# Closing a layer's expert sum halfway through its last unit

## The chip, the cores and the metric

The kernel runs on one core of a Trainium2 chip. The metric is the device time of one execution in microseconds; the lower, the better. Engines: PE is TensorE (PEld its weight loads), DVE is VectorE, ACT is ScalarE, POOL is GpSimd, SP is SyncE, whose queue issues most plain DMAs.

## What is computed

Two layers over 256 latent and 256 context tokens of width 1024. Each layer has a token mixer (latent attention in layer 0, grouped-query attention in layer 1) and then an expert retrieval: every token chooses 16 of 16384 experts for each of 8 heads, takes the dot product of itself with each chosen row of `u`, and adds up the rows of `v` with gate times gelu of that dot product as weights.

```
def chunk(args):
    tc, ec, gc = args
    a = jax.nn.gelu(jnp.einsum('td,thkd->thk', tc, u_tab[ec]), approximate=False)
    return jnp.einsum('thk,thkd->td', gc * a, v_tab[ec])

for i in range(DEPTH):
    ...
    x = x + g_a * y
    h = modulate(rmsnorm(x, p['norm_ffn']), sh_f, sc_f)
    x = x + g_f * peer_ffn(h, *p['peer'])
    ...
return rmsnorm(x, norm_out)
```

## The kernel before

The tokens stand in four chunks of 128 (two of context, two of latent tokens). The expert part runs over 48 **units**: a unit is one chunk and one head, 8 units to a chunk; units 0 to 31 are layer 0, units 32 to 47 are the latent chunks of layer 1. A unit has 16 **slots**, one for each chosen expert, in four **groups** of four. `FIRST` is 32; units 31 and 47 are each layer's last.

For each slot POOL issues an indirect gather of 128 rows of 2048 floats (1 MB: `u` row and `v` row) into one of up to 15 places of `arena`. DVE takes the dot product with `h` over the first 1024 columns (L2167, `dots`). For each group ACT applies gelu to the four dots (L1555) and writes four diagonal matrices `dg`, 128 x 64, each holding weight times identity for the two token halves (L1562); eight stand in a ring. PE then multiplies diagonal and `v` columns (L1309, `combine`): each slot takes four matmuls of 64x64 by 64x512, for two column halves `m` and two token halves `r`. Slots go in pairs, even and odd (`o`). The even slot's halves go to their own output partitions and the odd slot's to the other ones, `bank[2 * r + m][64 * (r ^ o) ...]`, so that a pair uses all four 64x64 quarters of the array and each row half has banks of its own. Each pair's last matmul raises `slots_free`, on which later gathers and ACT's ring of diagonals wait.

The sums over a chunk's 8 units stay in banks 0 to 3. The last two slots of a chunk are multiplied by `last_products` (L1282), even slot first, so that parts of the accumulators close early (`closed`). Then ACT copies the two even parts of 64 x 1024 out of the banks (`copy_accumulators`, L1876 and L1877), DVE adds the odd parts from the other partitions to them, multiplies by the gate row and adds the product to `x` (`add_output`, L2199 to L2205, which ends with `evac_done`).

Behind unit 31 the second layer begins (`second_layer`, one for each engine). ACT squares `x` of chunk 3 with a sum (L1372), DVE makes the mean (L2211), ACT the root, DVE the reciprocal, ACT the scaled rows (`z_ready`). PE transposes them (L714), ACT and DVE copy them out with shift and scale, and PE makes keys and values (L1126). PE also makes two sets of queries for chunk 2 (L1134, weights `w_q_half`), which need nothing of chunk 3; SP loads the second half of these weights when the last slots are free. First scores are L1155. Behind unit 47 ACT and DVE do the final norm, and SP stores the output.

Each engine runs its instructions in the order in which they are written, with waits on semaphores; nothing reorders the work at run time. In the profile a float32 matmul stands as two rows.

## Time and profile before

| | us |
|---|---|
| median of 3 runs | 2359.23 (2358.74 to 2362.9) |
| the profiled execution | 2362.36 |
| its span | 2360.6 |
| PE busy | 1633.6 (69%) |
| DVE busy | 1556.4 (66%) |
| ACT busy | 850.9 (36%) |
| POOL busy | 946.8 (40%) |

Busy shares are means over very different stretches. The page's line of GB/s over 40 slices of 59 us shows where the DMA engines are full and where they are not; the timeline shows, for a stretch, what each engine does and what ended its idle time (in brackets); the chain of waits follows back what ended last.

### The profile page before, as it was taken

Reading aid. Unit: us, or ns where it says so; the run is one execution under the profiler, and the core shown is the slowest. Engines: PE = TensorE matmul, PEld = TensorE weight load, DVE = VectorE, ACT = ScalarE, POOL = GpSimd, SP = SyncE. Lnnn points to the kernel's source line nnn. Section 1 sums busy time; section 2 is a strip of 40 time slices with the busy share of each in tenths; the row PEclk is TensorE's granted clock in tenths of the full one; section 3 lists DMA queues with packets and bytes.
Section 4 is the critical chain, followed back from the end, with each engine's and each line's share of the span. In section 5 each row is a group of like instructions: output and inputs, shape, how many; then the busy total and the mean of one; then the engine's idle time right before and its main releaser. Section 6 shows DMA issues by size and latency. Waiting matters only on the chain.

```text
span 2360.6 us, 27277 instructions
## 1 busy us (share of the span) xinstructions
PE 1633.6 (69%) x9141; PEld 717.0 (30%) x9141; DVE 1556.4 (66%) x3642; ACT 850.9 (36%) x2538; POOL 946.8 (40%) x840
## 2 busy tenths in 40 slices
PE   7997887768777666758555656569787765545654
PEld 3654543323333223324111211125453311111111
DVE  1226677887766667877767665554867878766654
ACT  2223444435443333443423423233423332332322
POOL 1212344444454344444544444410343644444441
PEclk8999998888988788989777876889998977777677
DMA  9997899999999999999999999982699999999996
GB/s 398 383 365 290 342 391 419 420 421 410 421 413 420 420 420 420 419 420 420 421 419 416 421 421 420 421 344 89 256 393 417 420 421 422 421 422 421 421 421 252
DMA packets 139162, 924.77 MB, mean 392 GB/s; under 512 B 17015, under 2 KB 22935, under 8 KB 32270
## 3 DMA queue, kind: packets, MB, share of 16 engines
q0 software_dynamic: 112816, 807.16, 82.9%
q1 hardware_dynamic: 26062, 115.86, 12.3%
q8 instruction: 72, 1.18, 0.2%
q14 instruction: 68, 0.56, 0.1%
q10 hardware_dynamic: 144, 0.01, 0.0%
HBM read 921.82 MB, written 1.15 MB: 391 GB/s over the span
## 4 chain that ended last, share of the span: by engine, by line
DMA 47%; PE 24%; DVE 16%; issue 5%; ACT 4%; POOL 3%; SPq 0%; POOLq 0%; DVEq 0%; ACTq 0%
DMA arena<-in_uv,small 44%; PE bank L1309 10%; DVE arena L2167 8%; PE bank L754 3%; POOL arena L693 3%; PE bank L719 2%; ACT aux L1562 2%; PE bank L151 1%; PE bank L901 1%; DMA arena<-in_ada 1%; PE bank L740 1%; DVE aux L2089 1%; PE bank L731 1%; PE bank L1185 1%; ACT small L1555 1%
## 5 line engine op out<-in xcount | busy, mean ns | idle before, releaser
L1309 PE MATMUL bank<-arena,aux 64*64 64x512 f32 x6016 | 955.1, 783 | 645.5 <-ACT aux L1562 607.0
L693 POOL DMA_INDIRECT arena<-in_uv,small x764 | 900.0, 1178 | 1204.4 <-PE bank L1309 882.2
L2167 DVE CUSTOM_DVE_ANT_0 arena<-arena,h 128x1024 f32<-128x1024 f32 x764 | 921.1, 1226 | 485.7 <-DMA arena<-in_uv,small 479.4
L1309 PEld LDWEIGHTS bank<-arena,aux 64*64 64x64 f32 x6016 | 272.4, 175 | 1275.5 <-ACT aux L1562 726.3
L1555 ACT ACTIVATE small<-small 128x4 f32<-128x4 f32 (+2 forms) x198 | 40.5, 205 | 1156.8 <-DVE small L2167 1156.7
L1546 ACT ACTIVATE aux<-small 128x64 f32<-128x64 f32 x768 | 204.3, 336 | 11.3 <-DVEq L2158 2.6
L1562 ACT ACTIVATE aux<-aux,small 128x64 f32<-128x64 f32 x768 | 204.9, 336 | 6.8 <-ACT small L1555 0.5
L754 PE MATMUL bank<-hT,aux 128*128 128x256 f32 (+1 forms) x752 | 163.7, 374 | 5.0 <-DMA aux<-in_w_query 2.7
L754 PEld LDWEIGHTS bank<-hT,aux 128*128 128x128 f32 x752 | 134.1, 197 | 48.9 <-issue 28.1
L1518 ACT ACT_TABLE_LOAD x67 | 86.0, 1283 | 1.2
L2167 DVE DVE_READ_ACCUMULATOR2_ANT small<- 128x1 f32 x768 | 63.0, 82 | 0.0
L1535 ACT ACT_TABLE_LOAD x47 | 60.3, 1283 | 0.8
L146 POOL DMA_DIRECT2D mod_rows<-aux x24 | 12.4, 522 | 118.2 <-DVE aux L1954 70.1
L151 PE MATMUL bank<-arena,aux 128*32 128x512 f32 x288 | 39.5, 661 | 15.1 <-DMA arena<-in_ada 8.7
L719 PE MATMUL bank<-arena,hT 128*128 128x384 f32 x128 | 45.7, 517 | 3.0 <-ACT hT L1415 3.0
L2087 DVE MAX8 aux<-bank 128x8 f32<-128x128 f32 x84 | 25.0, 297 | 33.3 <-PE bank L762 24.7
L740 PE MATMUL bank<-arena 128*128 128x256 f32 x192 | 44.8, 383 | 0.0
L740 PEld LDWEIGHTS bank<-arena 128*128 128x128 f32 x192 | 35.8, 190 | 10.9 <-issue 4.0
L2031 DVE TENSOR_TENSOR aux<-bank,aux 128x256 f32<-128x256 f32 x16 | 6.8, 425 | 48.3 <-ACT aux L1439 39.9
L2116 DVE TENSOR_TENSOR aux<-small 128x512 f32<-128x512 uint32 x46 | 31.8, 691 | 2.9
L2118 DVE TENSOR_TENSOR aux<-aux,small 128x512 f32<-128x512 f32 x46 | 31.9, 693 | 1.6
L719 PEld LDWEIGHTS bank<-arena,hT 128*128 128x128 f32 x128 | 25.8, 204 | 23.1 <-ACT hT L1415 4.1
(265 smaller groups left out, 1575.9 us busy)
## 6 DMA issues: line engine op xcount, KB each, us to landing
arena<-in_ada SPq DMA_DIRECT2D x36, 1024.0 KB, 10.3
aux<-in_w_query SPq DMA_DIRECT2D x43, 512.0 KB, 7.9
arena<-in_uv,small POOLq DMA_INDIRECT x764, 17.5
arena<-in_w_head SPq DMA_DIRECT2D x16, 512.0 KB, 10.1
hT<-in_ada SPq DMA_DIRECT2D x7, 1024.0 KB, 8.6
arena<-in_w_qkv SPq DMA_DIRECT2D x3, 2048.0 KB, 8.8
h<-in_ada SPq DMA_DIRECT2D x5, 1024.0 KB, 12.8
arena<-in_w_o SPq DMA_DIRECT2D x4, 1024.0 KB, 10.1
```

What stands on the lines that cost most here:

```text
L151: last = self.nc.tensor.matmul(bank[s * Q:(s + 1) * Q, :], cs[:, k, :], weights[:, 2 * s:2 * s + 2, :], start=(k == 0), stop=(k == KD - 1))
L693: nc.gpsimd.indirect_dma_start(out=slot_at(pos), out_offset=None, in_=d["uv"][unit // FIRST], in_offset=bass.IndirectOffsetOnAxis(ap=self. ...
L719: last = nc.tensor.matmul(b[:, 0:HALF], hT_at(k, c * P, P), self.w_in[half][:, k, :], start=(k == 0), stop=(k == KD - 1))
L740: last = nc.tensor.matmul(b[:, half * 256:half * 256 + 256], wq_head[:, k, half * P:half * P + P], cT[:, k, at:at + 256], start=(k == 0), ...
L754: last = nc.tensor.matmul(Q_BANK[:, side * 256 + at:side * 256 + at + width], weights[:, k, :], hT_at(k, lo, width), start=(k == 0), stop= ...
L1309: last = nc.tensor.matmul(bank[2 * r + m][out:out + 64, :], self.dg[rr, (s + o) % 8, :], slot_at(at)[rr, cols], start=first, stop=False)
L1518: nc.scalar.activation(self.warm, self.iota[:, 0:1], ACT.Gelu).then_inc(warmed, 1)
L1535: nc.scalar.activation(self.gate[:, m % 4, :], self.top, ACT.Exp, bias=self.nb, accum_out=self.es).then_inc(gate_done, 1)
L1546: last = nc.scalar.mul(self.gid[:, k, :], self.ident2, self.gate[:, m % 4, g * GRP + k:g * GRP + k + 1])
L1555: nc.scalar.activation(self.w[:, n % 2, ks], self.a[:, n % 2, ks], ACT.Gelu).then_inc(gelu_done, 1)
L1562: nc.scalar.mul(self.dg[:, s % 8, :], self.gid[:, k % GRP, :], self.w[:, n % 2, k:k + 1]).then_inc(diag_ready, 1)
L2167: last = nc.vector.tensor_tensor_reduce(out=slot_at(at)[:, 0:D], in0=slot_at(at)[:, 0:D], in1=h[:, c * D:(c + 1) * D], scale=1.0, scalar=0 ...
```

## The change

It concerns units 31 and 47 alone (`LAST`). The accumulators close after their second group instead of their fourth: the last pair of group 1 goes through `last_products`. ACT copies the even parts ahead of its third group, and DVE runs `add_output` between the first two and the last two dot products of the third group (`early`, without `evac_done`). The eight slots of groups 2 and 3 go through the new `last_half_products`: slot by slot, each token half into its own partitions of banks 6 and 7, one bank for each column half. When they are done, `add_last_half` multiplies each bank by the gate and adds it to `x`, column half by column half, with no copy through ACT; ACT squares each column half as it is ready (`half_squares`), and `z_mean` adds the two sums.

In `second_layer`, PE's queries are moved: four of the eight matmuls of the first set stand ahead of the transposes, four behind; the second set, of which two matmuls stood ahead of them, stands behind the keys and values. ACT squares the first queries behind its copies of the transposed rows, and DVE does its copies ahead of the queries' mean.

```diff
+LAST = (FIRST - 1, UNITS - 1)
+LAST_BANKS = (6, 7)
...
+        def bank_closes(n, g):
+            return g == NG // 2 - 1 if n in LAST else closes(n, g)
...
-                    query_rows(3, 0)
-                    query_rows(5, 1, range(0, 2))
-                    pe.wait_ge(ptr_copied, 3)
+                    query_rows(3, 0, range(0, 4))
                     mix_transposes(3)
-                    query_rows(5, 1, range(2, 4))
+                    query_rows(3, 0, range(4, KD))
...
-                    query_rows(5, 1, range(4, 6))
+                    query_rows(5, 1, range(0, 4))
                     turned_transposes(4)
-                    query_rows(5, 1, range(6, KD))
+                    query_rows(5, 1, range(4, KD))
...
+                def last_half_products(n, g):
+
+                    if g == NG // 2:
+                        pe.wait_ge(ptr_copied, 3) if n < FIRST else pe.wait_ge(ft_copied, 12)
+                    for k in range(g * GRP, g * GRP + GRP):
+                        s = n * TOPK + k
+                        pe.wait_ge(diag_ready, s + 1)
+                        for m in range(2):
+                            cols = slice(D + 512 * m, D + 512 * m + 512)
+                            for r in range(2):
+                                rr = slice(64 * r, 64 * r + 64)
+                                last = nc.tensor.matmul(bank[LAST_BANKS[m]][rr, :], self.dg[rr, s % 8, :], slot_at(self.place[s])[rr, cols],
+                                                        start=k == TOPK // 2, stop=k == TOPK - 1)
+                            if k == TOPK - 1 and m == 0:
+                                last.then_inc(half_summed, 1)
+                        if k % 2:
+                            last.then_inc(slots_free, 1)
...
                 def combine(n, g):
 
+                    if n in LAST and g >= NG // 2:
+                        last_half_products(n, g)
+                        return
...
-                        if half and closes(n, g):
+                        if half and bank_closes(n, g):
                             last_products(s)
...
+                def half_squares(c, e):
+
+                    for m in range(2):
+                        cols = slice(512 * m, 512 * m + 512)
+                        act.wait_ge(half_added, 2 * (e // NC) + m + 1)
+                        last = nc.scalar.activation(h[:, c * D + 512 * m:c * D + 512 * m + 512], x[:, c, cols], ACT.Square,
+                                                    accum_out=(self.half_ssq if m else ssq)[:, c:c + 1])
+                    last.then_inc(zsq_done, 1)
...
-                    copy_accumulators(NC - 1)
                     warm_sqrt()
-                    act.wait_ge(evac_done, NC)
-                    squares(3, zsq_done)
+                    half_squares(3, NC - 1)
                     z_sqrt(3)
                     z_rows(3)
+                    z_copies(3, range(0, 4))
                     raw_squares(3)
-                    z_copies(3, range(0, 4))
...
+                        if n in LAST and g == NG // 2:
+                            copy_accumulators(n // H)
...
+                def add_last_half(e):
+
+                    c = ORDER[e]
+                    for m in range(2):
+                        b, cols = bank[LAST_BANKS[m]], slice(512 * m, 512 * m + 512)
+                        dve.wait_ge(slots_free, (e + 1) * H * TOPK // 2) if m else dve.wait_ge(half_summed, e // NC + 1)
+                        link(nc.vector.tensor_tensor(b[:], b[:], self.gate_f[:, cols], ALU.mult))
+                        nc.vector.tensor_tensor(x[:, c, cols], x[:, c, cols], b[:], ALU.add).then_inc(half_added, 1)
+                    dve.wait_ge(half_added, 2 * (e // NC) + 2)
                     dve.sem_inc(evac_done, 1)
...
                             dots(n, g, (0, 1))
                             fill.run(2 * (n * NG + g))
+                            if n in LAST and g == NG // 2:
+                                add_output(n // H, *evac_stage(n // H), early=True)
                             dots(n, g, (2, 3))
```

TensorE at the end of layer 0, with line numbers of each kernel's own. A row is an instruction and how often it stands in a row; L1309 and L1282 are the products of before, L1134 the queries, L714 the transposes, L1126 keys and values, L1142 other transposes, L1155 the first scores. Before:

```order
L1309 MATMUL bank<-arena,aux 64x512 x328
L1282 MATMUL bank<-arena,aux 64x512 x8
L1134 MATMUL bank<-arena,hT 128x512 x10
L714 MATMUL bank<-ident,h 128x128 x8
L1134 MATMUL bank<-arena,hT 128x512 x2
L1126 MATMUL bank<-arena,hT 128x256 x16
L1142 MATMUL bank<-ident,aux 128x128 x4
L1134 MATMUL bank<-arena,hT 128x512 x2
L1142 MATMUL bank<-ident,h 128x128 x2
L1134 MATMUL bank<-arena,hT 128x512 x2
L1155 MATMUL bank<-arena 128x512 x2
```

The changed kernel there, where L1301 is the new product, L1140 the queries, L720 the transposes, L1132 keys and values, L1161 the first scores:

```order
L1301 MATMUL bank<-arena,aux 64x512 x32
L1140 MATMUL bank<-arena,hT 128x512 x4
L720 MATMUL bank<-ident,h 128x128 x8
L1140 MATMUL bank<-arena,hT 128x512 x4
L1132 MATMUL bank<-arena,hT 128x256 x16
L1148 MATMUL bank<-ident,aux 128x128 x4
L1140 MATMUL bank<-arena,hT 128x512 x4
L1148 MATMUL bank<-ident,h 128x128 x2
L1140 MATMUL bank<-arena,hT 128x512 x4
L1161 MATMUL bank<-arena 128x512 x2
```

Ten matmuls of queries stood ahead of the transposes, four do now; the 32 products of the last eight slots stand in one row.

VectorE at the end of the kernel: the last dot product of unit 47 (`ISA` with `gathered`, the second `ISA` reads its sum), and what came behind it. Before:

```order
L2167 ISA arena,small<-arena,h 128x1024 [waits gathered8_107]
L2167 ISA small 128x1
L2199 TENSOR_TENSOR aux<-bank,arena 64x512 [waits acc_copied_125,closed_126]
L2200 TENSOR_TENSOR aux<-bank,arena 64x512 [waits chain_122]
L2199 TENSOR_TENSOR aux<-bank,arena 64x512 [waits acc_copied_125,slots_free_115,chain_122]
L2200 TENSOR_TENSOR aux<-bank,arena 64x512 [waits chain_122]
L2204 TENSOR_TENSOR aux<-aux,arena 128x1024 [waits chain_122]
L2205 TENSOR_TENSOR x<-x,aux 128x1024 [waits chain_122]
```

The changed kernel, where L2205 is the dot product, from slot 9 to slot 11 of unit 47 (places 12, 13 and 14):

```order
L2205 ISA arena,small<-arena,h 128x1024 [waits gathered12_111]
L2205 ISA small 128x1
L2237 TENSOR_TENSOR aux<-bank,arena 64x512 [waits acc_copied_125,closed_126]
L2238 TENSOR_TENSOR aux<-bank,arena 64x512 [waits chain_122]
L2237 TENSOR_TENSOR aux<-bank,arena 64x512 [waits acc_copied_125,slots_free_115,chain_122]
L2238 TENSOR_TENSOR aux<-bank,arena 64x512 [waits chain_122]
L2242 TENSOR_TENSOR aux<-aux,arena 128x1024 [waits chain_122]
L2243 TENSOR_TENSOR x<-x,aux 128x1024 [waits chain_122]
L2205 ISA arena,small<-arena,h 128x1024 [waits gathered13_112,chain_122]
L2205 ISA small 128x1
L2205 ISA arena,small<-arena,h 128x1024 [waits gathered14_113]
```

The six adds have moved from behind slot 15 to between slots 9 and 10; layer 0's last unit has the same order.

## Rows read from the trace of the kernel before

**Rows 1.** The page, 40 equal slices of the span: DMA busy tenths and GB/s.

```profile
DMA  9997899999999999999999999982699999999996
GB/s 398 383 365 290 342 391 419 420 421 410 421 413 420 420 420 420 419 420 420 421 419 416 421 421 420 421 344 89 256 393 417 420 421 422 421 422 421 421 421 252
```

**Rows 2.** The chain of waits in time order: start us, us, what.

```profile
1577.31 8.82 DMA arena<-in_w_qkv
...
2343.94 2.54 PE bank L1282 x14
```

**Rows 3.** Timeline, end of layer 0: start us, us, engine, line, operation [idle before <-releaser].

```profile
1555.77 5.87 PE L1309 MATMUL bank<-arena,aux 64*64 64x512 f32 x32 [4.52 <-ACT aux L1562]
...
1558.60 1.23 DVE L2167 CUSTOM_DVE_ANT_0 arena<-arena,h 128x1024 f32<-128x1024 f32 x1 [1.25 <-DMA arena<-in_uv,small]
...
1563.56 1.23 DVE L2167 CUSTOM_DVE_ANT_0 arena<-arena,h 128x1024 f32<-128x1024 f32 x1 [1.25 <-DMA arena<-in_uv,small]
...
1565.71 6.02 PE L1309 MATMUL bank<-arena,aux 64*64 64x512 f32 x32 [4.07 <-ACT aux L1562]
...
1573.43 1.23 DVE L2167 CUSTOM_DVE_ANT_0 arena<-arena,h 128x1024 f32<-128x1024 f32 x1 [1.24 <-DMA arena<-in_uv,small]
...
1574.87 2.40 PE L1282 MATMUL bank<-arena,aux 64*64 64x512 f32 x16
...
1576.85 0.58 ACT L1876 COPY arena<-bank 64x512 f32<-64x512 f32 x1 [1.57 <-PE bank L1282]
...
1578.14 0.69 DVE L2199 TENSOR_TENSOR aux<-bank,arena 64x512 f32<-64x512 f32 x1 [3.48 <-ACT arena L1877]
...
1582.41 1.23 DVE L2205 TENSOR_TENSOR x<-x,aux 128x1024 f32<-128x1024 f32 x1
...
1583.72 1.06 ACT L1372 ACTIVATE h<-x 128x1024 f32<-128x1024 f32 x1 [2.96 <-DVEq L2206]
...
1586.16 1.98 PE L1134 MATMUL bank<-arena,hT 128*128 128x512 f32 x4 [0.69 <-DMA arena<-in_w_qkv]
...
1587.99 1.04 PE L714 MATMUL bank<-ident,h 128*128 128x128 f32 x8
...
1602.18 1.02 PE L1155 MATMUL bank<-arena 128*128 128x512 f32 x2
```

**Rows 4.** Stretches: length; busy us (and instructions); granted clock, DMA share, GB/s last.

```profile
1560.00:1561.00 1.00, 1.00 (x12) 0.38 (x8) 0.00 (x0) 0.00 (x0) 0.00 (x0) 0.87 0.96 401
1564.00:1565.00 1.00, 0.00 (x0) 0.00 (x0) 0.80 (x2) 0.17 (x1) 0.00 (x0) 0.50 0.28 115
...
2328.00:2329.00 1.00, 1.00 (x12) 0.34 (x8) 0.00 (x0) 0.00 (x0) 0.00 (x0) 0.87 1.01 418
...
2345.00:2346.00 1.00, 1.00 (x12) 0.17 (x4) 0.00 (x0) 0.00 (x0) 0.00 (x0) 0.83 0.00 0
...
1577.30:1602.20 24.90, 22.80 (x79) 1.00 0.97 372
```

**Rows 5.** Timeline, weight loads of one group at the full clock.

```profile
2334.14 0.15 PEld L1309 LDWEIGHTS bank<-arena,aux 64*64 64x64 f32 x4 [0.28 <-issue]
2334.57 0.15 PEld L1309 LDWEIGHTS bank<-arena,aux 64*64 64x64 f32 x4 [0.28 <-issue]
```

**Rows 6.** Timeline, end of the kernel.

```profile
2323.86 5.83 PE L1309 MATMUL bank<-arena,aux 64*64 64x512 f32 x32 [4.71 <-ACT aux L1562]
...
2333.66 3.66 PE L1309 MATMUL bank<-arena,aux 64*64 64x512 f32 x32 [3.97 <-ACT aux L1562]
...
2343.69 2.74 PE L1282 MATMUL bank<-arena,aux 64*64 64x512 f32 x16
...
2354.55 0.15 DVE L2211 TENSOR_SCALAR small<-small 128x1 f32<-128x1 f32 x1 [1.27 <-ACT h L1372]
```

**Rows 7.** Groups by line and shape over the span: busy us, mean ns | idle before.

```profile
L2071 DVE TENSOR_TENSOR x<-x,bank 128x512 f32<-128x512 f32 x12 | 8.2, 686 | 0.4
L2070 DVE TENSOR_TENSOR bank<-bank,arena 128x512 f32<-128x512 f32 x8 | 5.6, 696 | 0.3
```

More of the change, by code:

```diff
@@ L353, in trunk @@
             sem(n) for n in ("slots_free", "dots_done", "gelu_done", "gate_ready", "gid_done", "diag_ready", "acc_free"))
[L354 removed]
+        chain, warmed, part_used, acc_copied, closed, half_summed, half_added = (
+            sem(n) for n in ("chain", "warmed", "part_used", "acc_copied", "closed", "half_summed", "half_added"))
         kv_loaded, gqa_loaded, rows1_loaded = (
@@ L2190, in _, with add_output @@
                 norm_rows(1, self.mix_rows[:, 1], self.gate_f, hf_ready)
-                def add_output(e, stage, other):
+                def add_output(e, stage, other, early=False):
                     c = ORDER[e]
                     for m in range(2):
-                        dve.wait_ge(slots_free, (e + 1) * H * TOPK // 2) if m else dve.wait_ge(closed, 2 * e + 2)
+                        dve.wait_ge(slots_free, (e + 1) * H * TOPK // 2 - early * TOPK // 4) if m else dve.wait_ge(closed, 2 * e + 2)
                         dve.wait_ge(acc_copied, 4 * e + 2 * m + 2)
```

23 lines of the change are left out of this document (15 added, 8 removed).

## The prediction

> **What bounds the kernel now.** I read the 40 slices of the page first. For most of the span the DMA engines are full at 420 GB/s: the gathers of expert rows set the pace there, and nothing that the change does to engines is worth anything in those slices. Two places stand out [rows 1]: a hole of three slices between the layers (344, 89, 256 GB/s) and the last slice (252). The change works just ahead of both. Then the chain of waits: at both places it runs through the last products of a layer's last unit, and at the layer's end it goes on to a wait of TensorE for the query weights [rows 2]. Then the timeline of each end. Layer 0's last unit has its last dot product at 1573.43 and its last product ends at 1577.27; ScalarE's copies begin at 1576.85, VectorE's adds at 1578.14, `x` is whole at 1583.64, and TensorE has the next layer's first scores at 1602.18 [rows 3]. The end of the kernel has the same chain: last product over at 2346.43, the mean of the final norm at 2354.55, the span's end at 2360.6, 6.05 us later [rows 6].
>
> Between 1577.3 and 1602.2 TensorE is busy 22.80 of 24.90 us, at the full clock [rows 4]. So after layer 0 it isn't the chain through the norm that counts, but how early TensorE is done with the products and how much work it has then. That decides most of what follows.
>
> *The early sum on VectorE* stands in the program after dots 8 and 9 and ahead of dots 10 and 11 (see the order above), and VectorE runs in order. It waits for the accumulators to close, then for ScalarE's copies. Group 1's products begin at 1555.77 as before; the clock is 0.50 until about 1560.26 (0.87 in the slice from 1560) [rows 3, 4], so 4.49 us hold 2.61 passes, and the fourth pass, which closes what the copies read, ends 1.39 x 0.86 = 1.20 later, at 1561.5. Copies begin 0.26 after that in the old trace (the second pass of the closing two slots ends at 1574.87 + 2 x 0.86 = 1576.59, and ScalarE starts at 1576.85), and the first add 1.29 after the first copy; from there to `x` whole it takes 5.50 us [rows 3]. So VectorE is free again at 1561.7 + 1.29 + 5.5 = 1568.5. It had been free since 1559.83. The gather of slot 11 had landed by 1563.56 and that of slot 10 before it, so both wait; at 1.24 us each the two dots end at 1571.0 instead of 1564.79, 6.2 us late.
>
> *The products behind them.* The first product of group 2 came 0.92 us after the last dot (1564.79 to 1565.71); it now waits for one diagonal, not two, which I take as 0.27 less: 1571.65. TensorE has been idle then for some 9 us. In the old trace the clock falls to 0.50 in an idle stretch of 4 us (1564 to 1565), and a group that starts there runs at half for 4.4 to 4.5 us before it rises [rows 4, 6]. With 4.6 us at half the clock (2.67 passes) and 13.33 passes at 0.86, the 16 passes take 16.06 us and end at 1587.7. Dots 12 to 15 are all done by about 1576.1 (VectorE makes up 1.24 us a slot against gathers 2.48 apart), so nothing but TensorE's own pace counts. Before: 1577.27. That is +10.4 us. The bounds: 3.4 to 6 us at half the clock, +9.8 to +11.1.
>
> *From there to the next layer's scores.* The same matmuls remain (22.8 us), in another order. The wait for the second half of the query weights (0.69 us [rows 3]) goes away, as their use is moved behind; but four passes of queries (3.4 us) are now all that covers the chain to the transposes. That chain: second half of the sum, VectorE's product and add (0.70 + 0.69) [rows 7] after those of the first half, half a square, one more small add, then the old way to the transposes, at most 4.3 us from the square's start [rows 3]. It comes to 5 to 6.4 us behind the last product, so TensorE idles 2 to 3 us, where it idled 2.1. The shorter norm chain is thus worth nothing here: what was on the path was TensorE. Sum for the layer's end: +10.5. The late second load of query weights (it waits for the last slot's release, so it starts 10 us later and took about 9) lands near 1597; the moved matmuls need it at some 1605. It costs nothing; without that cover it would cost what it lands after 1605. ScalarE's squares of the queries, now behind the copies, have 7 us of matmuls as cover.
>
> *The end of the kernel.* Group 1 starts at 2323.86, at half the clock until about 2328.26 [rows 4, 6]. By the same steps: closed at 2329.5, adds done at 2336.5, dots 10 and 11 at 2339.0, first product at 2339.7, last at 2355.75. Before: 2346.43, so +9.3. From there it took 8.12 us to the mean; now 0.3 of latency, the first half's product and add mostly under the last pass, then 1.45 for the second half, 0.8 for half a square, 0.2 for the added small sum: 3.4. So -4.7, and the end of the kernel is +4.6.
>
> *The rest.* ScalarE's four copies (0.58 us each) now lie between two groups, when it has nothing else; the slots in the ring are released in the same steps, and no gather waits for the last unit's second half but those of the next layer, which wait for its choice of experts anyway.
>
> Sum: 10.5 + 4.6 = **+15.1 us**. The profiled execution took 2360.6 us in its span (2362.36 with what lies around it); it would be 2375.7. The median of the runs is 2359.23, some 3 us under the profiled one, which gives **2374.3**.
>
> **Rivals.**
> *The clock stays up.* TensorE works twice as long, and if it is at full clock from group 1 on, the closing comes 2.2 us sooner and the 16 passes take 13.8 us. That is 4.5 us less at each end: +6, **2365**. For it: in the old tail one group, at 2333.66, ran its four passes in 3.66 us, at the full clock [rows 6]. Against: the 9 us of idle time ahead of the late group.
> *The clock stays down.* No row shows the array half used for long. If two quarters don't raise the clock, 16 passes take 27.5 us, 11.5 more at each end: +38, **2397**. Against: in the old tail the clock rose to 0.83 in the slice from 2345, after a stretch in which part of the passes used two quarters alone [rows 4].
> *The two halves take turns.* In the old code the two row halves write to different banks (`bank[2 * r + m]`), and the closing products, two quarters at a time, ran eight matmuls in 2.40 us [rows 3]: side by side. In the new code both halves of a slot write to one bank. If they then run one after the other, it is 32 passes: 13.8 us more at each end, +43, **2402**. The Trainium skill speaks for this one: TensorEngine Tiling (Array Packing), section Restrictions and Gotchas, says that different row tiles cannot access the same PSUM bank at the same time and that software has to keep them apart. No row of the trace shows such a pair, so it neither agrees nor disagrees.
> *The early sum finds room.* This is the case that isn't slower. If VectorE had the adds done by 1562.3, between dots, dots 10 and 11 would be on time and the products would keep the gathers' pace (1.72 us a slot against 2.48). Then the last product ends at 1579.9 (full clock) to 1581.9 at the layer's end, +2.6 to +4.6, and at 2347.9 at the kernel's end, +1.5 - 4.7 = -3.2: together -0.6 to +1.4, and some 2 less if TensorE's idle time goes too: **2357 to 2361**. It needs the accumulators closed some 6 us sooner than the trace allows. In this case too the layer's end gets no faster.
>
> **How the numbers follow.** Late products with a clock that rises in between: 0.64, on its own 2368 to 2381. Clock up: 0.12. Clock down: 0.08. Taking turns: 0.05. Early sum finds room, or something like it that I don't see: 0.11. The forecast is the first, 2374. The range from 2357 to 2382 takes in the first, the second and the last; it leaves out the clock that stays down, the halves in turn and edges of the first, under 2 in 10. A difference of 0.2% (4.7 us) is about what a measurement of this kernel can tell from none: slower by more takes the first, most of the second, the third and the fourth, 0.86; within it 0.11; faster 0.03.
>
> **What would show it.** In the trace of the changed kernel: VectorE's six early adds should begin near 1563 and 2331 and end some 5.5 us later, with dots 10 and 11 back to back behind them (if they start ahead of dot 10's landing, the last rival is right). Group 2's products should start near 1571.7 and 2339.7, and the unit's products should then run without a gap to about 1588 and 2356: 16 us is my case, 14 the clock up, 27 the clock down, 30 the halves in turn, told apart by the granted clock. TensorE should be as busy as before from there to the first scores, which come near 1612.7. The mean of the final norm should come 3.4 us after the last product. I'd be wrong if the products start on time, or if the first scores come less than 24 us after the last product.

## The result

| | before | changed |
|---|---|---|
| median of 6 runs, side by side (us) | 2358.98 (2358.49 to 2363.23) | 2376.20 (2371.01 to 2377.07) |
| the profiled execution | 2362.36 | 2377.07 |
| its span | 2360.6 | 2375.3 |

By the medians the change costs 17.2 us. The ratio is 1.0066, 95% interval 1.0056 to 1.0077, which is 13 to 18 us. The forecast was 2374.3 in a range of 2357 to 2382, with a chance of 0.86 for slower; the measured median lies 1.9 us above it.

### The profile page after: what moved, and what is told of

Its sections match the earlier page's. It is cut to its first block, busy times and chain, and to the rows that moved or that the text cites. A ratio compares the mean times of both kernels' runs of the same rounds, so it can differ in the third digit from the quotient of the medians.

```text
span 2375.3 us, 27294 instructions
## 1 busy us (share of the span) xinstructions
PE 1648.4 (69%) x9141; PEld 724.9 (31%) x9141; DVE 1561.5 (66%) x3652; ACT 851.6 (36%) x2542; POOL 934.5 (39%) x840
## 3 DMA queue, kind: packets, MB, share of 16 engines
HBM read 921.82 MB, written 1.15 MB: 389 GB/s over the span
## 4 chain that ended last, share of the span: by engine, by line
DMA 45%; PE 27%; DVE 16%; issue 5%; ACT 4%; POOL 3%; SPq 0%; POOLq 0%; DVEq 0%; ACTq 0%
DMA arena<-in_uv,small 44%; PE bank L1336 10%; DVE arena L2205 7%; PE bank L760 3%; POOL arena L699 3%; PE bank L725 2%; ACT aux L1589 2%; PE bank L153 1%; PE bank L1301 1%; PE bank L907 1%; PE bank L1084 1%; PE bank L746 1%; DVE aux L2127 1%; DMA arena<-in_ada 1%; PE bank L1140 1%
## 5 line engine op out<-in xcount | busy, mean ns | idle before, releaser
L699 POOL DMA_INDIRECT arena<-in_uv,small x764 | 886.4, 1160 | 1226.6 <-PE bank L1336 892.4
L1336 PE MATMUL bank<-arena,aux 64*64 64x512 f32 x5888 | 931.9, 781 | 629.4 <-ACT aux L1589 595.3
L2205 DVE CUSTOM_DVE_ANT_0 arena<-arena,h 128x1024 f32<-128x1024 f32 x764 | 920.4, 1226 | 466.5 <-DMA arena<-in_uv,small 460.1
L1336 PEld LDWEIGHTS bank<-arena,aux 64*64 64x64 f32 x5888 | 264.6, 174 | 1242.0 <-ACT aux L1589 709.8
L2205 DVE DVE_READ_ACCUMULATOR2_ANT small<- 128x1 f32 x768 | 62.8, 82 | 0.0
L1301 PE MATMUL bank<-arena,aux 64*64 64x512 f32 x128 | 33.3, 682 | 20.0 <-ACT aux L1589 20.0
## 6 DMA issues: line engine op xcount, KB each, us to landing
arena<-in_w_head SPq DMA_DIRECT2D x16, 512.0 KB, 10.2
arena<-in_w_o SPq DMA_DIRECT2D x4, 1024.0 KB, 10.5
```

Of the source, the lines that this page charges most:

```text
L699: nc.gpsimd.indirect_dma_start(out=slot_at(pos), out_offset=None, in_=d["uv"][unit // FIRST], in_offset=bass.IndirectOffsetOnAxis(ap=self. ...
L1301: last = nc.tensor.matmul(bank[LAST_BANKS[m]][rr, :], self.dg[rr, s % 8, :], slot_at(self.place[s])[rr, cols], start=k == TOPK // 2, stop= ...
L1336: last = nc.tensor.matmul(bank[2 * r + m][out:out + 64, :], self.dg[rr, (s + o) % 8, :], slot_at(at)[rr, cols], start=first, stop=False)
L2205: last = nc.vector.tensor_tensor_reduce(out=slot_at(at)[:, 0:D], in0=slot_at(at)[:, 0:D], in1=h[:, c * D:(c + 1) * D], scale=1.0, scalar=0 ...
```

## The profile after

First the page of the changed kernel: GB/s in 40 slices of its span, and the group of the new products (busy us, mean ns of one row | idle time ahead of them and what ended it).

```profile
GB/s 399 376 364 289 364 399 420 421 419 410 421 421 419 420 419 420 419 420 420 420 418 409 421 422 421 420 273 72 272 386 407 421 421 421 421 421 421 421 421 223
...
L1301 PE MATMUL bank<-arena,aux 64*64 64x512 f32 x128 | 33.3, 682 | 20.0 <-ACT aux L1589 20.0
```

The full slices are as they were [rows 1]. The hole between the layers is deeper (273, 72, 272 against 344, 89, 256) and the last slice emptier (223 against 252): so what has grown lies at the two layer ends, as far as slices of 59 us show it. The 128 rows of the new product are busy for 33.3 us, and TensorE stood idle for 20.0 us ahead of them.

The timeline of the changed kernel at the end of layer 0 (start us, us, engine, line, operation, in brackets the idle time before and what ended it); the `DVE L2205` at 1553.53 is slot 8's dot:

```profile
1553.53 1.22 DVE L2205 CUSTOM_DVE_ANT_0 arena<-arena,h 128x1024 f32<-128x1024 f32 x1 [1.25 <-DMA arena<-in_uv,small]
...
1556.64 1.95 PE L1286 MATMUL bank<-arena,aux 64*64 64x512 f32 x16
...
1558.63 0.58 ACT L1913 COPY arena<-bank 64x512 f32<-64x512 f32 x1 [3.91 <-PE bank L1286]
...
1559.92 0.69 DVE L2237 TENSOR_TENSOR aux<-bank,arena 64x512 f32<-64x512 f32 x1 [2.67 <-ACT arena L1914]
...
1564.18 1.23 DVE L2243 TENSOR_TENSOR x<-x,aux 128x1024 f32<-128x1024 f32 x1
1565.44 1.23 DVE L2205 CUSTOM_DVE_ANT_0 arena<-arena,h 128x1024 f32<-128x1024 f32 x1
...
1566.59 1.22 DVE L2205 CUSTOM_DVE_ANT_0 arena<-arena,h 128x1024 f32<-128x1024 f32 x1
...
1568.59 16.46 PE L1301 MATMUL bank<-arena,aux 64*64 64x512 f32 x64 [10.00 <-ACT aux L1589]
...
1584.23 0.70 DVE L2253 TENSOR_TENSOR bank<-bank,arena 128x512 f32<-128x512 f32 x1 [11.82 <-PE bank L1301]
...
1584.98 3.70 PE L1140 MATMUL bank<-arena,hT 128*128 128x512 f32 x8
...
1589.79 1.09 PE L720 MATMUL bank<-ident,h 128*128 128x128 f32 x8 [1.11 <-ACT h L1765]
...
1608.58 1.88 PE L1161 MATMUL bank<-arena 128*128 128x512 f32 x4
```

Read VectorE first. The six early adds run from 1559.92 to 1565.41; slot 10's dot follows at 1565.44 and slot 11's at 1566.59 with no idle time between, so both had been waiting. ScalarE's third group comes behind them, and the first product of the second half at 1568.59, after 10.00 us in which TensorE did nothing. Then 16 passes stand in one row of 16.46 us, and at 1584.98 TensorE goes on to the queries without a gap.

Since one execution stands some us ahead of or behind another by then, I compare places by their distance from the start of slot 8's dot (1553.53 here). Before, this dot stands in the trace as

```profile
1556.12 1.23 DVE L2167 CUSTOM_DVE_ANT_0 arena<-arena,h 128x1024 f32<-128x1024 f32 x1 [1.26 <-DMA arena<-in_uv,small]
```

The last product ends 31.52 us behind it, where it was 21.15 [rows 3]; the first scores come 55.05 us behind it, where they came 46.06 behind it.

Stretches of the same trace (length; busy us and instructions of PE, PEld, DVE, ACT, POOL; granted clock, DMA share, GB/s):

```profile
1568.00:1569.00 1.00, 0.41 (x2) 0.32 (x4) 1.00 (x3) 0.97 (x5) 0.00 (x0) 0.50 0.06 25
...
1572.00:1573.00 1.00, 1.00 (x6) 0.38 (x4) 0.40 (x2) 0.89 (x4) 0.00 (x0) 0.50 0.88 377
1573.00:1574.00 1.00, 1.00 (x6) 0.29 (x4) 0.00 (x0) 0.98 (x2) 0.00 (x0) 0.66 1.03 442
1574.00:1575.00 1.00, 1.00 (x6) 0.30 (x4) 0.00 (x0) 0.53 (x2) 0.00 (x0) 1.00 0.77 328
1585.05:1608.58 23.53, 22.42 (x78) 13.51 (x79) 9.84 (x28) 7.80 (x27) 0.00 (x0) 1.00 0.99 374
...
1618.00:1619.00 1.00, 1.00 (x4) 0.66 (x4) 0.93 (x4) 0.27 (x1) 0.00 (x0) 0.50 0.00 0
```

The passes begin at 0.50 (1.2 GHz) and have 1.00 (2.4 GHz) from some 1573.7 on (0.66 is the mean of the stretch from 1573). From the last product to the scores TensorE is busy 22.42 of 23.53 us (22.80 of 24.90 before [rows 4]): it is the bound there, as it was. The weight loads of the passes at the full clock, two to a row:

```profile
1575.00 0.15 PEld L1301 LDWEIGHTS bank<-arena,aux 64*64 64x64 f32 x2 [0.28 <-issue]
1575.43 0.15 PEld L1301 LDWEIGHTS bank<-arena,aux 64*64 64x64 f32 x2 [0.28 <-issue]
```

A pair follows the one before after 0.43 us, as the rows of four did [rows 5]: half the array is used, for the same time a pass.

The timeline at the end of the kernel, slot 8's dot first:

```profile
2333.83 1.23 DVE L2205 CUSTOM_DVE_ANT_0 arena<-arena,h 128x1024 f32<-128x1024 f32 x1 [1.25 <-DMA arena<-in_uv,small]
...
2336.31 1.22 DVE L2205 CUSTOM_DVE_ANT_0 arena<-arena,h 128x1024 f32<-128x1024 f32 x1 [1.25 <-DMA arena<-in_uv,small]
...
2340.89 0.69 DVE L2237 TENSOR_TENSOR aux<-bank,arena 64x512 f32<-64x512 f32 x1 [3.35 <-ACT arena L1914]
...
2346.41 1.22 DVE L2205 CUSTOM_DVE_ANT_0 arena<-arena,h 128x1024 f32<-128x1024 f32 x1
...
2349.55 16.80 PE L1301 MATMUL bank<-arena,aux 64*64 64x512 f32 x64 [10.03 <-ACT aux L1589]
...
2365.53 0.70 DVE L2253 TENSOR_TENSOR bank<-bank,arena 128x512 f32<-128x512 f32 x1 [12.16 <-PE bank L1301]
...
2369.27 0.15 DVE L2263 TENSOR_SCALAR small<-small 128x1 f32<-128x1 f32 x1
```

The same picture: slot 9's dot is over at 2337.5, VectorE waits 3.35 us for ScalarE's copies, adds for 5.5 us, and only at 2346.41 takes up slot 10. The mean of the final norm (L2263) comes 2.92 us behind the last product's end at 2366.35, where it came 8.12 us behind it [rows 6]: that part of the change does what it says. From slot 8's dot the mean is 35.44 us away. Before, it was 30.48, from this row on:

```profile
2324.07 1.23 DVE L2167 CUSTOM_DVE_ANT_0 arena<-arena,h 128x1024 f32<-128x1024 f32 x1 [1.25 <-DMA arena<-in_uv,small]
```

## The experiments

They were timed in three sets, each beside the kernel before, which took 2359.16, 2358.83 and 2358.72 us. What comes "over before" is against the one of its own set. Marks (places in a trace) of single executions scatter too: in the kernels here whose layer end is the old one, the first scores come 45.1 to 45.9 us behind slot 8's dot (46.06 in the trace of before), and in the two others whose kernel end is the old one, the mean comes 28.78 and 30.47 us behind it (30.48). So a mark of one profile is good to some 1 to 1.7 us. At the kernel's end most of this is the clock: the old last product ends 21.13 us behind slot 8's dot where the last group runs at the full clock (the trace with the change at the layer's end alone) and 22.36 behind it where it doesn't (before).

### Each end alone

`e1_tail_alone` has the change at the kernel's end and the old layer end with the old order of queries; `e2_layer_end_alone` the reverse (`LAST = (FIRST - 1,)`, and the old final norm).

```diff
-LAST = (FIRST - 1, UNITS - 1)
+LAST = (UNITS - 1,)
```

> The change at the end of the kernel alone; layer 0's last unit and the order behind it are as before. My theory (the early sum on VectorE holds dots 10 and 11 back some 6 us, and the products behind them run two passes a slot on TensorE, so that the last product is some 9 to 10 us late, of which the shorter way to the mean gives 5 back): 4 to 6 us over the kernel before. The rival that all of the loss is made between the layers, and the end is what the change gains at: 3 us under the kernel before.

Measured: 2365.57 us, ratio 1.0026 (1.0017 to 1.0036), 6.4 over before.

> The change at the end of layer 0 alone (with the new order behind it); the end of the kernel is as before. My theory: 9 to 12 us over the kernel before, and with the run of the other end alone it adds up to the whole change. The rival (all of the loss at the kernel's end): no difference.

Measured: 2370.56 us, ratio 1.0045 (1.0030 to 1.0060), 11.4 over before. The two make 17.8, the whole 17.2: each end costs by itself, and they add up. The median at the kernel's end is a little over the 4 to 6 us that I expected, the layer's end is in its 9 to 12.

### The early adds behind the dots

The adds of the first half stand behind slot 15's dot in place of between the dots 9 and 10, at both ends; the passes, the order of queries and the rest are as in the changed kernel.

```diff
-                            if n in LAST and g == NG // 2:
-                                add_output(n // H, *evac_stage(n // H), early=True)
                             dots(n, g, (2, 3))
+                            if n in LAST and g == NG - 1:
+                                add_output(n // H, *evac_stage(n // H), early=True)
```

> The changed kernel with the early sum moved on VectorE from between slots 9 and 10 to behind slot 15 of the same unit, at both ends; products, banks and order stay as they are in the change. My theory: dots 10 and 11 are on time, group 2's products start within 1 us of the last dot of their group as before, the last product is 3 to 5 us late at the layer's end and 1 to 2 us late at the kernel's end, where the way to the mean is 5 shorter. Together -1 to +2 us against the kernel before, 12 to 16 us under the changed kernel. The rival that the two passes a slot alone make the loss, wherever the adds stand: as the changed kernel, 13 to 17 us over the kernel before.

Measured: 2363.13 us, ratio 1.0017 (1.0007 to 1.0027), 4.0 over before. Of the changed kernel's 17.2 us, 13.2 go when six instructions of VectorE move. Its timeline at the end of layer 0 (slot 8's dot at 1550.11):

```profile
1559.56 16.71 PE L1301 MATMUL bank<-arena,aux 64*64 64x512 f32 x64 [3.56 <-ACT aux L1589]
1576.20 3.70 PE L1140 MATMUL bank<-arena,hT 128*128 128x512 f32 x8
...
1599.88 1.88 PE L1161 MATMUL bank<-arena 128*128 128x512 f32 x4
```

```profile
1568.67 0.69 DVE L2237 TENSOR_TENSOR aux<-bank,arena 64x512 f32<-64x512 f32 x1
...
1575.52 0.70 DVE L2253 TENSOR_TENSOR bank<-bank,arena 128x512 f32<-128x512 f32 x1 [1.36 <-PE bank L1301]
```

(The traced execution is the fastest of the twelve, 2358.65 us; what I read from it are distances inside one trace.) The passes begin 9.45 us behind slot 8's dot, not 15.06, and end 26.16 behind it, 5.4 sooner than in the changed kernel. The adds, from 1568.67 on, lie under the passes; VectorE even waits 1.36 us for the second half's sum. ScalarE's copies stand where the change put them, so they aren't the cost. I had expected -1 to +2 us. What I had left out is that the passes start at half clock here too: they take 16.71 us, end 5.0 us later than the products of before, and the first scores come 3.7 us later.

### The new order of the queries alone

The kernel before, with the new order of queries, copies and squares at the start of the second layer and nothing else.

```diff
-                    query_rows(3, 0)
-                    query_rows(5, 1, range(0, 2))
+                    query_rows(3, 0, range(0, 4))
                     pe.wait_ge(ptr_copied, 3)
                     mix_transposes(3)
-                    query_rows(5, 1, range(2, 4))
+                    query_rows(3, 0, range(4, KD))
...
```

> The kernel before with nothing but the new order of the queries, copies and squares behind layer 0. My theory says that TensorE's work between the last product and the first scores is what counts there: six matmuls of queries more stand behind the transposes, which themselves wait for the norm, so the first scores are 3 to 4 us late, and so is the kernel. The rival, that the chain through the norm counts and the wait for the query weights goes away: 0 to 1.3 us sooner.

Measured: 2364.47 us, ratio 1.0024 (1.0014 to 1.0034), 5.3 over before. TensorE in its timeline (slot 8's dot at 1550.67):

```profile
1573.05 3.70 PE L1134 MATMUL bank<-arena,hT 128*128 128x512 f32 x8 [1.26 <-DMA arena<-in_w_qkv]
1581.36 1.94 PE L714 MATMUL bank<-ident,h 128*128 128x128 f32 x8 [4.61 <-ACT h L1737]
1583.09 4.34 PE L1134 MATMUL bank<-arena,hT 128*128 128x512 f32 x8
...
1601.70 1.88 PE L1155 MATMUL bank<-arena 128*128 128x512 f32 x4
```

The transposes come 30.69 us behind slot 8's dot, 1.2 sooner than before, and the scores 51.03, 5.0 later: with the old, long chain behind the last product, four matmuls of queries cover it badly and TensorE idles for 4.61 us. Behind that the clock is at half (0.50 until some 1584.5): the transposes and the queries behind them take 1.94 and 4.34 us, where the changed kernel has 1.09 and 3.60. These 1.6 us I had not expected; without them the 5.0 would be in my 3 to 4. In the changed kernel the idle time there is 1.11 us. So the short chain and the new order belong together, and together they gain no more than the idle time that was there, 2.1 us in the trace of before.

### The clock ahead of the late products

The changed kernel with 32 matmuls of the identity into a bank that nothing reads, in TensorE's idle time.

```diff
                         pe.wait_ge(ptr_copied, 3) if n < FIRST else pe.wait_ge(ft_copied, 12)
+                        rehearse(bank[5], 32)
```

> The changed kernel with 32 matmuls of the 128x128 identity into a bank that nothing reads, put on TensorE ahead of the late products of both layer ends, in its idle time. Theory (the 16 passes take 16.5 to 16.8 us and not 13.8 because TensorE starts them at half clock after 10 us of idle time): the granted clock is full through the passes, they take some 13.8 us, and each end is about 3 us shorter: 5 to 6 us under the changed kernel, some 2370 to 2372 us. Rival (the clock doesn't set the passes' time there, or the added matmuls delay them): no change against the changed kernel, 2376 to 2378 us, or more.

Measured: 2371.66 us, ratio 1.0049 (1.0031 to 1.0067), 12.8 over before, 4.4 less than the changed kernel. Timeline of TensorE, then a stretch at the start of the products:

```profile
1558.73 7.41 PE L714 MATMUL bank<-ident 128*128 128x128 f32 x64
1568.70 13.95 PE L1302 MATMUL bank<-arena,aux 64*64 64x512 f32 x64 [2.56 <-ACT aux L1590]
```

```profile
1568.00:1569.00 1.00, 0.30 (x2) 0.20 (x4) 1.00 (x3) 0.91 (x4) 0.00 (x0) 1.00 0.06 25
```

With 2.56 us of idle time ahead of them in place of 10.00, the passes start at clock 1.00 and take 13.95 us in place of 16.46; at the kernel's end they take 13.95 in place of 16.80, and the last product is over 28.71 us behind slot 8's dot in place of 32.52 (1.0 of these 3.8 us is an earlier start of the passes). So the trace shows what the clock costs the passes. The times agree with it, but don't settle it: the interval overlaps with the changed kernel's (1.0056 to 1.0077), and 4.4 us is short of the 5 to 6.

### The adds between the dots, one at a time

At the kernel's end alone (the layer's end is the old one) the early adds stand singly behind the dots 11, 12, 14 and 15. These are the four additions of the parts; the last two of the six, the gate multiplication and the addition to `x`, the first form of this kernel leaves out, and so do `e8_tail_clock` and `e9_tail_split`, further down.

```diff
+                                steps = add_steps(n // H, *evac_stage(n // H))
                                 dots(n, g, (2, 3))
+                                next(steps)
...
+                                dots(n, g, (0,))
+                                next(steps)
+                                dots(n, g, (1,))
...
+                                dots(n, g, (2,))
+                                next(steps)
+                                dots(n, g, (3,))
+                                next(steps)
```

> The change at the kernel's end alone (layer end as before), with VectorE's six early adds no longer in a row ahead of dot 10 but singly behind the dots 11 to 15. Theory (what costs at the kernel's end is the 5.5 us that the row of adds puts ahead of the dots, less the shorter path behind the last product): the last dots end about 5 us sooner than with the row of adds, and the kernel takes 0 to 2 us less than before, 2357 to 2359 us. Rival (the adds cost their time wherever they stand between the dots): 4 to 6 us over before, as the change at the kernel's end alone, which measured 2365.6 us.

Measured: 2357.57 us, ratio 0.9992 (0.9983 to 1.0000). The whole form has both instructions behind slot 15's dot:

```diff
                                 dots(n, g, (3,))
                                 next(steps)
+                                next(steps)
```

> The change at the kernel's end alone with the six early adds spread behind the dots 11 to 15, whole this time: the kernels run before with spread adds left out the gate multiplication and the addition of the first half of the unit's sum. Theory (these two instructions stand behind the last dot, beside TensorE's products, and cost nothing): as the kernel that left them out, 2356 to 2359 us, 0 to 3 us under before. Rival (they delay the second half's sum, or the spread adds cost where they stand): 2360 us or more.

Measured: 2358.36 us, ratio 0.9993 (0.9983 to 1.0003): no difference from before, some 7 us less than the change at that end with the adds in a row (0.4 under before against 6.4 over). TensorE in its timeline:

```profile
2333.59 15.64 PE L1303 MATMUL bank<-arena,aux 64*64 64x512 f32 x64 [4.55 <-ACT aux L1591]
```

4.55 us of idle time stand ahead of the passes, not 10.03. So it isn't the adds that cost, but that they stood in a row ahead of two dots that TensorE's next group needs.

### Spread adds, with the clock and with smaller groups

Both again at the kernel's end alone: with 12 matmuls of the identity ahead of the products, and besides with ScalarE's last group in three pieces.

```diff
                         pe.wait_ge(ptr_copied, 3) if n < FIRST else pe.wait_ge(ft_copied, 12)
+                        rehearse(bank[5], 12)
```

> The change at the kernel's end alone with the early adds spread behind the dots 11 to 15, and 12 matmuls of the identity ahead of the late products, so that these start at full clock. Theory: 2 to 3 us under the same kernel without the matmuls, so 2 to 5 us under before, 2354 to 2357 us. Rival (the products end with the last dots, which set the end whatever the clock): the same as without the matmuls, 2357 to 2359 us.

Measured: 2358.76 us, ratio 0.9992 (0.9984 to 1.0001). The last product ends 23.82 us behind slot 8's dot (25.08 without these matmuls), but the time of the runs shows nothing of the 1.3 us, and nothing of the 2 to 3 that I expected; it lies where the rival had it.

```diff
-enumerate(((0, 3), (3, 4)) if closes(n, g) else ((0, 4),)):
+enumerate(((0, 2), (2, 3), (3, 4)) if n == UNITS - 1 and g == NG - 1 else ((0, 3), (3, 4)) if closes(n, g) else ((0, 4),)):
...
-                        if o == GRP - 1 or o == GRP - 2 and closes(n, g):
+                        if o == GRP - 1 or o == GRP - 2 and closes(n, g) or o == 1 and n == UNITS - 1 and g == NG - 1:
```

The second hunk is VectorE's signal behind slot 13's dot. (What the expectation calls ScalarE's softmax group is the group of gelu and diagonals.)

> As the kernel with spread adds and 12 matmuls of the identity, and ScalarE's last softmax group of the kernel's end in three pieces (slots 12 and 13, 14, 15) in place of two (12 to 14, 15), so that the late products of slots 12 and 13 can start sooner. Theory (the products stand back to back behind the piece of slots 12 to 14, which comes late): 1 to 2 us under that kernel, 2352 to 2355 us. Rival (ScalarE's additional instructions cost as much as the earlier start gains): the same or up to 1 us more, 2354 to 2358 us.

Measured: 2356.62 us, ratio 0.9988 (0.9977 to 0.9999), 2.1 us under that kernel by the medians. That is over the theory's 2352 to 2355, inside the rival's range, and the intervals of the two kernels overlap. And its whole form:

> The whole form of the kernel with spread adds at the kernel's end, 12 matmuls of the identity ahead of the late products and ScalarE's last group in three pieces. Theory: as the form that left two instructions out, 2355 to 2358 us, 1 to 4 us under before. Rival (what was left out is worth the gain): 2358 to 2361 us.

Measured: 2356.78 us, ratio 0.9991 (0.9982 to 1.0000). Its timeline, TensorE and then VectorE (slot 8's dot at 2321.00):

```profile
2326.10 2.94 PE L714 MATMUL bank<-ident 128*128 128x128 f32 x24
2330.36 13.95 PE L1304 MATMUL bank<-arena,aux 64*64 64x512 f32 x64 [1.31 <-ACT aux L1592]
```

```profile
2329.72 0.69 DVE L2259 TENSOR_TENSOR aux<-bank,arena 64x512 f32<-64x512 f32 x1
2331.05 1.23 DVE L2210 CUSTOM_DVE_ANT_0 arena<-arena,h 128x1024 f32<-128x1024 f32 x1 [0.64 <-DMA arena<-in_uv,small]
...
2347.30 0.15 DVE L2285 TENSOR_SCALAR small<-small 128x1 f32<-128x1 f32 x1
```

An add of 0.69 us fits into the gap ahead of a dot, and VectorE still waits 0.64 us for the next gather. The mean comes 26.30 us behind slot 8's dot, 2.5 to 4.2 us sooner than in the ends of the old form. The median is 1.9 us under before and the interval ends at 1.0000: the best whole version here, but by less than a measurement of this kernel can tell from none.

### Both ends, mended

The changed kernel at both ends with spread adds and 12 matmuls of the identity ahead of the products (ScalarE's three pieces at the kernel's end alone).

> The changed kernel, both layer ends, with the two costs taken away that the runs so far show: the early adds spread behind the dots, and 12 matmuls of the identity ahead of the late products (ScalarE's last group in three pieces at the kernel's end alone). Theory (late start and half clock are the loss, and at the layer's end the last product then ends 1.5 to 2 us later than before and the first scores 0 to 1 us later): 2355 to 2360 us, no difference from before that could be measured. Rival (two passes for a slot cost 4 to 5 us at the layer's end even so): 2361 to 2364 us.

Measured: 2359.04 us, ratio 0.9999 (0.9990 to 1.0008). TensorE at the end of layer 0 (slot 8's dot at 1553.27):

```profile
1562.62 7.08 PE L1302 MATMUL bank<-arena,aux 64*64 64x512 f32 x32 [1.75 <-ACT aux L1590]
1570.01 7.08 PE L1302 MATMUL bank<-arena,aux 64*64 64x512 f32 x32 [0.30 <-ACT aux L1590]
...
1581.91 1.09 PE L720 MATMUL bank<-ident,h 128*128 128x128 f32 x8 [1.19 <-ACT h L1766]
...
1600.70 1.88 PE L1161 MATMUL bank<-arena 128*128 128x512 f32 x4
```

The change can be brought back to the old time, not below it. The last product of the layer's end is over 23.82 us behind slot 8's dot, 2.7 us later than before, since a slot still costs two passes (two rows of 7.08 us, with 0.30 us of idle time between them); the first scores come 47.43 us behind the dot, 1.4 to 2.3 us later than the old ends have them. Both marks are later than I expected (1.5 to 2 and 0 to 1 us), the time is as expected. The kernel's end gives that back: the mean comes at 26.32, 2.5 to 4.2 sooner.

### The kernel before with the clock kept up

The kernel before with 12 matmuls of the identity ahead of the last group of each layer.

```diff
                 def combine(n, g):

+                    if n in (FIRST - 1, UNITS - 1) and g == NG - 1:
+                        rehearse(bank[5], 12)
```

> The kernel before with nothing but 12 matmuls of the identity ahead of the last group of units 31 and 47. Theory (there too the last group starts at half clock after 3.7 us of idle time, and takes 5.4 us for what 3.7 us do at full clock): the last product comes 1 to 1.7 us sooner at each end, the kernel 1 to 3 us sooner, 2356 to 2358 us; so part of the gain of the kernels with these matmuls isn't the change's. Rival (what waits behind the last product hides it): 2358.5 to 2359.5 us.

Measured: 2359.59 us, ratio 1.0001 (0.9992 to 1.0011): no gain. Kernel's end, TensorE, then ScalarE, then a stretch:

```profile
2330.39 6.60 PE L1311 MATMUL bank<-arena,aux 64*64 64x512 f32 x32 [3.40 <-ACT aux L1564]
2336.92 2.94 PE L708 MATMUL bank<-ident 128*128 128x128 f32 x24
2339.80 1.95 PE L1311 MATMUL bank<-arena,aux 64*64 64x512 f32 x16
```

```profile
2337.14 0.82 ACT L1564 ACTIVATE aux<-aux,small 128x64 f32<-128x64 f32 x3
```

```profile
2341.00:2342.00 1.00, 1.00 (x13) 0.35 (x9) 0.00 (x0) 0.00 (x0) 0.00 (x0) 1.00 0.00 0
```

The clock is 1.00 in the products, and they take 3.71 us from 2339.80 on. In the trace of before they begin with the row

```profile
2341.05 2.89 PE L1309 MATMUL bank<-arena,aux 64*64 64x512 f32 x16 [3.73 <-ACT aux L1562]
```

and end at 2346.43, 5.38 us. But the identity matmuls end only at 2339.86, while ScalarE had the diagonals of the last group from 2337.14 on; before, TensorE started 0.64 us behind that instruction's start. They hold the products up by some 2 us, more than the 1.7 that the clock gives. But this trace isn't a fair trial. The group ahead of them ran at half clock for most of its 6.60 us and ended at 2336.99, 0.8 us ahead of where the products could have begun; in the trace of before it ran in 3.66 us [rows 6], and 3.73 us were idle. In the two other traces with this end the idle time is 1.11 and 2.03 us. So the room for 2.94 us of added matmuls differs from one execution to the next, and was too small in three of four. At the layer's end the same run holds the products up by 0.8 us, and the clock falls to 0.50 behind them, from 1575.2 to 1578.5: the queries take 10.55 us where the other old ends of the experiments have 8.85, and the first scores come 48.07 us behind slot 8's dot. So this run doesn't tell whether a kept clock would help the kernel before. The kernels above have 3.5 to 10 us ahead of their late products, room enough for these matmuls.

## Why the prediction was right

**Where it is bound.** TensorE is the bound from the last product to the next layer's scores: right in the main (22.42 busy of 23.53 us). One of the signs that I gave for being wrong came true: the scores come less than 24 us behind the last product. It was too sharp a sign, as the old layer ends of the experiments have 23.95 to 24.8 us there, three of six under 24. But the shorter chain isn't worth nothing, as I had said: with the new order it took away 1.0 us of TensorE's idle time (2.1 in the trace of before, 1.1 now).

**The early sum on VectorE.** Forecast: adds begin 6.9 us behind slot 8's dot and end 12.4 behind it, with the dots 10 and 11 back to back behind them, done at 14.9. Measured at the layer's end: 6.39, 11.88 and 14.28; at the kernel's end 7.06, 12.54 and 14.95. (Dots back to back begin 1.15 us apart, not 1.24.) Right, and shown to be the cause: with the adds elsewhere 13.2 of the 17.2 us are gone.

**The price of a pass and the clock.** 0.86 us a pass at full clock: right (16 passes in 13.95 us with the clock kept up). Half clock for the first 4.6 us, 16.06 in all: a little small, 16.46 and 16.80, since the clock stayed at 0.50 for 5.1 and 5.8 us. The idle time ahead, which I put at 9 us, is 10 by the prediction's own times (1561.5 to 1571.65), and 10.00 and 10.03 in the trace. That the half clock comes from it, and costs the passes 2.5 us at the layer's end and 2.9 at the kernel's, is shown by the run with identity matmuls: with 2.56 us idle they take 13.95 us, the rival's 13.8.

**The last product.** +10.4 at the layer's end: +10.4. +9.3 at the kernel's end: +10.2 (32.52 against 22.36). At the layer's end 5.4 of it come from the late start (against the run with the adds behind the dots), 5.0 from two passes a slot and their half clock; with the clock kept up as well, 2.7 of these 5.0 are left (the kernel with both ends mended).

**From there to the scores.** Forecast +10.5, measured +9.0 against the trace of before, +9.9 against 45.1, the middle of the old ends in the experiments. The step that was too dear is the chain to the transposes: I took 5 to 6.4 us behind the last product and 2 to 3 us of idle time; it took 4.74 and 1.11. VectorE's first two instructions of the second half begin at 1584.23, ahead of the last product's end at 1585.05. At the kernel's end I had counted that, at the layer's end not. The late load of query weights cost nothing, as forecast: the queries that use it begin at 1601.49 with no idle time ahead of them.

**The end of the kernel.** Mean 3.4 us behind the last product: 2.92. Sum +4.6: +5.0 by these two traces, +6.4 by the runs.

**A term that the prediction has not.** Behind the scores the traced execution of the changed kernel loses another 1.4 us in the attention: its last output product ends 38.81 us behind the first scores, against 37.41. The granted clock is 0.50 from about 1614.6 to 1621.5 (the stretch from 1618 is one of it), 6.8 us where it was 3.4 before (1608.1 to 1611.5 in its trace). The run of the layer's end alone has the same 6.8 us and 38.78. But in the other twelve traces the clock is down for 3.4 us or not at all, also with the same order of queries (the kernels with the adds behind the dots and with both ends mended: not at all), and ten of the fourteen traces have 37.4 us from the scores to that product. So whether the 1.4 us belong to the change isn't shown.

**The sum.** The forecast was +15.1, the medians make 17.2, and the interval holds both. Part of that is luck: the chain was 1.5 us too dear, the last product at the kernel's end 0.9 too cheap and the attention, in the traced execution, 1.4, and these cancel in part.

**The rivals.** *The clock stays down*: no, it rose in both ends, 5.1 and 5.8 us into the passes of half an array. *The two halves take turns*: no. Two row halves that write to different partitions of one bank ran side by side, a pair of weight loads every 0.43 us; in turn the 16 passes would have been 32. The Trainium skill's TensorEngine Tiling (Array Packing), section Restrictions and Gotchas, had spoken for it; the trace doesn't bear it out for outputs in different partitions. The Trainium skill's PSUM — Partial Sum Buffer, section PSUM bank collisions raise a hardware error, quotes that rule too, but has a collision of two row tiles measured where bank and quadrant (32 partitions) are the same. This trace agrees with that narrower limit, as the two halves here lie in different quadrants. *The early sum finds room*: not in the order as written, but that is what the kernel with both ends mended makes of it: 2359.04 us, inside the 2357 to 2361 that I gave it. I had said that it needs the accumulators closed 6 us sooner. It doesn't: that kernel has the adds behind the dots that TensorE waits for, and the clock kept up. With all of the adds behind slot 15's dot and the clock not kept up the time is 4.0 us over before; singly spread adds at both ends without the identity matmuls weren't run.

**What stays open.** The medians of the kernels with identity matmuls and spread adds differ by less than their intervals, so whether the best of them is truly under the kernel before isn't settled. Nor is the longer half clock in the attention, nor whether a kept clock would help the kernel before.

## What to carry to other kernels

Work that is meant to be early, put into an engine's order ahead of what another engine waits for, is paid twice: it delays that engine by its own length and by what it waits for itself (here 5.5 us of adds behind 2.7 to 3.4 us of waiting), and here the idle time of 10 us that followed left TensorE at half clock for the first 5 to 6 us of the work behind. Ask of every moved step which dots, products or transfers stand behind it in the order, and put it piece by piece into gaps, or behind the last instruction that somebody waits for. And a shorter chain is worth at most the idle time of the engine that it ends at: here TensorE idled 2.1 us, and the change won 1.0 of them at the layer's end.

## What the runs showed of the hardware

Two 64x64 quarters on the diagonal of the array, with outputs in the two partition halves of one bank, take the same 0.43 us for a row (0.86 a float32 pass) as four quarters in four banks. With two quarters the granted clock still rose from 0.50 to 1.00, 5.1 and 5.8 us into the products of the changed kernel. Groups with four quarters had it 4.4 us in (2323.86 in the trace of before [rows 4, 6]) to 6.0 us in (2330.39 in the trace of the kernel before with identity matmuls, where the stretch from 2336 to 2337 has a mean of 0.82), so no difference between two and four quarters is shown. 24 rows of 128x128 identity matmuls took 2.94 us, and 2.56 us of idle time behind 64 of them left the clock at 1.00.
